# Output projections of a hybrid decoder trunk: the sums of squares run three groups behind the chunk instead of two, and root, scales and shifts one chunk later

**Profile.** One profiled execution on the slowest core, in us unless ns is written; L12 is line 12 of the kernel. 1 busy time (PEld: TensorE's weight loads), 2 busy tenths in 40 slices (PEclk: granted clock), 3 DMA queues, 4 the chain that ended last, 5 costly groups with the idle time before them and its releaser, 6 DMA issues.

```text
span 3125.5 us, 52488 instructions; the slowest of 8 cores (3119.4 to 3125.5 us)
## 1 busy us (share of the span) xinstructions
PE 2939.1 (94%) x18979; PEld 1543.6 (49%) x19120; DVE 1375.6 (44%) x2545; ACT 1147.3 (37%) x2057; POOL 231.5 (7%) x435
## 2 busy tenths in 40 slices
PE   3989999899999899999999999999999999999997
PEld 1555665556655466645655444444444344444443
DVE  2566414754145743176423464136422564146422
ACT  3455304443035632155322463135412463144411
POOL 1020100100000101010000010001000010010000
PEclk9999999999999999999999999999999999999999
DMA  9565874368623277543327734344444234434341
GB/s 191 90 104 94 143 129 75 61 108 142 123 43 67 49 132 132 94 82 55 82 41 149 156 62 85 72 84 78 78 75 74 43 61 86 80 74 88 68 81 54
DMA packets 53354, 280.27 MB, mean 90 GB/s; under 512 B 7888, under 2 KB 14464, under 8 KB 23920
## 3 DMA queue, kind: packets, MB, share of 16 engines
q0 software_dynamic: 36944, 250.56, 45.6%
q1 hardware_dynamic: 16160, 26.34, 3.1%
HBM read 506.72 MB, written 13.24 MB: 166 GB/s over the span
## 4 chain that ended last, share of the span: by engine, by line
PE 83%; DVE 6%; issue 4%; ACT 4%; DMA 2%; POOL 1%; DVEq 0%; ACTq 0%; POOLq 0%; SPq 0%
PE ps L417 75%; PE ps L375 2%; PE ps L471 2%; PE ps L448 1%; DVE tmpn L955 1%; DMA ring<-w_ada 1%; ACT h L699 1%; PE ps L400 1%; DVE x L984 1%; DVE acc L1077 1%; POOL acc L1395 1%; ACT sq L667 0%; DVE tmpn L1256 0%; DVE x L1304 0%; PE ps L594 0%
## 5 line engine op out<-in xcount | busy, mean ns | idle before, releaser
L417 PE MATMUL ps<-h,ring 128*128 128x384 bf16 (+1 forms) x7295 | 1390.3, 349 | 30.1 <-DVE aext L1106 13.0
L417 PEld LDWEIGHTS ps<-h,ring 128*128 128x128 bf16 x7360 | 714.6, 98 | 661.0 <-issue 54.2
L417 PE MATMUL ps<-fbuf,wide 128*128 128x384 bf16 (+1 forms) x5076 | 963.8, 347 | 2.4
L417 PEld LDWEIGHTS ps<-fbuf,wide 128*128 128x128 bf16 x5120 | 499.3, 98 | 441.5 <-issue 1.9
L1277 DVE TENSOR_TENSOR fbuf<-tmpw 128x384 bf16<-128x384 f32 (+1 forms) x640 | 395.7, 622 | 507.5 <-ACT tmpw L873 507.5
L667 ACT ACTIVATE sq<-x 128x384 bf16<-128x384 f32 (+1 forms) x344 | 190.5, 561 | 981.8 <-DVE x L984 949.7
L873 ACT ACTIVATE tmpw<-ps 128x384 f32<-128x384 f32 (+1 forms) x640 | 338.7, 532 | 556.9 <-PE ps L417 554.5
L984 DVE SCALAR_TENSOR_TENSOR x<-ps,modsP,x 128x256 f32<-128x256 f32 (+2 forms) x320 | 203.0, 641 | 678.4 <-PE ps L417 678.4
L699 ACT ACTIVATE h<-tmpn,modsP 128x512 bf16<-128x512 f32 (+2 forms) x320 | 191.2, 634 | 54.5 <-DVE tmpn L955 52.8
L955 DVE SCALAR_TENSOR_TENSOR tmpn<-x,modsP,rs 128x384 f32<-128x384 f32 (+2 forms) x304 | 180.6, 634 | 67.2 <-ACT rs L675 50.2
L375 PE MATMUL ps<-sq,onesM 128*128 128x384 bf16 (+1 forms) x342 | 122.1, 361 | 62.3 <-ACT sq L667 62.0
(11 more groups left out here) (128 smaller groups left out, 1550.0 us busy)
## 6 DMA issues: line engine op xcount, KB each, us to landing
ring<-w_ff POOLq DMA_DIRECT2D x64, 1024.0 KB, 10.3
wide<-w_ff POOLq DMA_DIRECT2D x64, 1024.0 KB, 10.0
ring<-w_ada POOLq DMA_DIRECT2D x48, 1024.0 KB, 10.7
ring<-w_even POOLq DMA_DIRECT2D x28, 1024.0 KB, 11.7
ring<-w_odd POOLq DMA_DIRECT2D x24, 1024.0 KB, 9.7
x<-x_b POOLq DMA_DIRECT2D x3, 1536.0 KB, 38.4
y_b<-x SPq DMA_DIRECT2D x3, 1536.0 KB, 9.4
xahead<-x_b POOLq DMA_DIRECT2D x4, 1024.0 KB, 6.9
```

Of the source, the lines that this page charges most:

```text
L417: mm = pe.matmul(t[:, 0:n], wt[:, k, oc * 128:(oc + 1) * 128], src[:, k, o:o + n], start=(k == 0), stop=(k == nk - 1))
```

**Old kernel.**

| what | value |
|---|---|
| time, median of 3 runs | 3129.37 us (3128.93 to 3130.06) |
| profiled execution, its own time | 3127.05 us |
| span of its slowest core | 3125.5 us (all cores 3119.4 to 3125.5) |
| TensorE matmuls, busy | 2939.1 us, 94% |
| VectorE, busy | 1375.6 us, 44% |
| ScalarE, busy | 1147.3 us, 37% |
| GpSimd, busy | 231.5 us, 7% |
| chain that ended last | TensorE 83%, VectorE 6%, issue 4%, ScalarE 4%, DMA 2% |

**Reference program.**

```python
for l in range(DEPTH):                       # DEPTH = 4, D_MODEL = 1024
    sh1, sc1, g1, sh2, sc2, g2 = modulation(c, l)
    h = modulate(rmsnorm(x, norm_g[l, 0]), sh1, sc1)
    y = even_mixer(h, ...) if l % 2 == 0 else odd_mixer(h, ...)   # ends in  (...) @ w_out
    x = x + g1[:, None, :] * y
    h = modulate(rmsnorm(x, norm_g[l, 1]), sh2, sc2)
    x = x + g2[:, None, :] * (jnp.square(jax.nn.relu(h @ w_ff1[l])) @ w_ff2[l])
# rmsnorm(x, g) = x * rsqrt(mean(x*x) + EPS) * g;  modulate(x, sh, sc) = x * (1 + sc) + sh
```

**Patch.** The sum of a chunk's squares now stands behind the group three chunks later, and the last three sums of a projection, not two, fall among the MLP's first groups. The root of a segment comes after the square of the next segment's third chunk instead of its second, and its scales and shifts each one chunk later; in the MLP likewise one group later. The number of PSUM banks and of buffers for squares stays.

```diff
--- before.py
+++ after.py
@@ -34,6 +34,7 @@
 NRING = 5
 NSQ = 3
 LAG = 4
+SQLAG = 3
 
 
 R_NG = 0
@@ -427,7 +428,7 @@
                     for oc in range(4):
                         gemm(b, wslot("out", b, l, g), oc, s, ("out", b, l, s, 4 * g + oc), src,
                              mixer=l if g == 0 and oc == 0 else None)
-                        i = 8 * s + 4 * g + oc - 2
+                        i = 8 * s + 4 * g + oc - SQLAG
                         if i >= 0:
                             stat_mm(b, 2 * l + 1, i // 8, i % 8)
 
@@ -602,8 +603,8 @@
                         pe.wait_ge(*wfull("f1", b, l, oc // 4))
                     gemm(b, wslot("f1", b, l, oc // 4), oc % 4, s, ("f1", b, l, oc, s), h,
                          hni=2 * l + 1 if oc == 0 else None)
-                    if s == 0 and oc < 2:
-                        stat_mm(b, 2 * l + 1, LAST[b], 6 + oc)
+                    if s == 0 and oc < SQLAG:
+                        stat_mm(b, 2 * l + 1, LAST[b], KC - SQLAG + oc)
             if with_ada:
                 ada(l + 1, 0)
                 ada(l + 1, 1)
@@ -704,10 +705,10 @@
             for s in segs(b):
                 for k in range(KC):
                     square(b, ni, s, k)
-                    if s > 0 and k == 1:
+                    if s > 0 and k == 2:
                         rsqrt(b, ni, s - 1)
-                    if s > 0 and 2 <= k < 6:
-                        shift(b, ni, s - 1, 2 * k - 4, 2 * k - 2)
+                    if s > 0 and 3 <= k < 7:
+                        shift(b, ni, s - 1, 2 * k - 6, 2 * k - 4)
 
         def conv_tail(b, l, j):
             for s in segs(b):
@@ -871,10 +872,10 @@
                 t, full = ps.drain(("f1", b, l, oc, s), ("rl", b, l, oc, s))
                 act.wait_ge(*full)
                 act.activation(out=tmpw[i % 3][:, 0:n], in_=t[:, 0:n], func=AF.Relu).then_inc(*inc("rl", b, l, oc, s))
-                if i == 1:
+                if i == 2:
                     rsqrt(b, 2 * l + 1, LAST[b])
-                if 2 <= i < 4:
-                    shift(b, 2 * l + 1, LAST[b], 4 * i - 8, 4 * i - 4)
+                if 3 <= i < 5:
+                    shift(b, 2 * l + 1, LAST[b], 4 * i - 12, 4 * i - 8)
             ni = 2 * l + 2
             for i, (g, s) in enumerate(f2_order(b)):
                 square(b, ni, s, g)
@@ -989,8 +990,8 @@
             for s in segs(b):
                 for k in range(KC):
                     residual(b, l, ni, 2, s, k, ("out", b, l, s, k))
-                    if s > 0 and 2 <= k < 6:
-                        scale(b, ni, s - 1, 2 * k - 4, 2 * k - 2)
+                    if s > 0 and 3 <= k < 7:
+                        scale(b, ni, s - 1, 2 * k - 6, 2 * k - 4)
 
         def conv_add(b, l, j):
             for s in segs(b):
@@ -1276,8 +1277,8 @@
                 r = tmpw[i % 3]
                 dve.tensor_tensor(out=fbuf[:, oc, o:o + n], in0=r[:, 0:n], in1=r[:, 0:n], op=ALU.mult).then_inc(
                     *inc("f", b, l, oc, s))
-                if 1 <= i < 3:
-                    scale(b, 2 * l + 1, LAST[b], 4 * i - 4, 4 * i)
+                if 2 <= i < 4:
+                    scale(b, 2 * l + 1, LAST[b], 4 * i - 8, 4 * i - 4)
                 if more and oc % 4 == 3 and s == LAST[b] and oc >= 7:
                     if oc == 7:
                         ada(l + 1, 0)
```

**Outcome.** Run time went down by 0.5%.

The changed kernel is faster: its time is 0.995 of the time before (95% interval 0.9935 to 0.9966). The medians of all 22 runs are 3120.41 us after and 3129.2 us before. All eight cores gained: their spans are 3099.9 to 3108.4 us, 3105.0 in the mean, against 3121.9 in the mean before. The profiled execution took 3109.96 us.

The account below looks back on a forecast made before the run. TensorE was taken to bound the kernel, losing time waiting for ScalarE's squares. First waits 12 us and later waits 5.5 us gave 17.5; with 10 us of slow groups about 27 us, so 3102 us, range 3095 to 3113.

Parts of the forecast that it names:

- The first waits: Output projections: one more group ahead of each first sum shrinks the eight first waits by 12 us.
- The later waits of block 0: Second segment of block 0's projections: one group of slack shortens the backlog once a projection, 5.5 us in all.
- Nothing is lost: Block 1's last segment: the MLP needs h some 0.6 us after the last, later shift, so no loss.
- The slow groups after the first wait: Groups behind each projection's first wait run slower, losing 14 us in eight; 10 us counted as won back.
- way to the other side: Projections: squares wait for TensorE, last shifts too late for MLP, 2 us lost each beyond gains, 3145 us; slower: 0.02.

**Why the prediction was right in direction and too large.**

The forecast was 3102 us, 27 us faster. The kernel became about 18 us faster, 3111 us against 3129 us (ratio 0.995, interval 0.9935 to 0.9966). Two steps of the forecast failed: it booked 10 us of recovered clock, of which 3.9 us were kept, and it put the MLP's waits for h at nothing, where 4.4 us came up.

**The main cause.** The gain comes from the first wait of each output projection. TensorE waits there for the first chunk's squares, whose time is set by the mixer's end on ScalarE and VectorE (in layer 1 of block 0 VectorE is at the mixer until 598.44 us, and the first sum starts at 600.19 us; in layer 2 of block 1 ScalarE is at it until 2527.58 us, and the sum starts at 2528.24 us), and the longer lag lets it do one more group of useful matmuls ahead of that wait. On core 6, the slowest before, the eight first waits fell from 23.8 to 9.9 us, in the mean of the eight cores from 24.2 to 11.2 us. With the lag of three put into the first segment alone, and nothing else moved, the kernel took 0.9944 of before; the whole change takes 0.995. With the whole change but a lag of two in the first segment it took 1.0004.

**The first waits, forecast 12 us: right.** They shrank by 13.9 us on core 6 and by 13.0 us in the mean of the eight. The assumption was that the square does not come earlier and that TensorE gains just one group. In layer 1 of block 0 the first sum stands 7.2 us after the start of the first group before (592.95 to 600.19) and now (589.15 to 596.36).

**The later waits of block 0, two in the second segment of each projection, forecast 5.5 us: right in kind and nearly in size.** They fell from 15.4 to 10.6 us in four projections, 4.8 us.

**"Nothing is lost" at the MLP: wrong, 4.4 us.** The prediction looked at the last segment's h, which the MLP needs late, and found it just in time; that was so. It overlooked the h of the segment before it. In block 1 there are only two segments, so the first segment's shifts lie between the last segment's chunks, and the MLP's first group reads that h the moment the projection ends. One chunk later, the last pair of shifts came too late: 0.82 and 0.29 us of wait in each of four projections. TensorE's waits for h in the projections and MLPs rose from 1.2 to 5.6 us. With the MLP's part of the change put back alone these waits stayed, 5.6 us in 11; with the projection's root, scales, shifts and later sums in their old places they were back at 1.2 us. The later sums are not what delays h: the first segment's last sum was done at 1831.70 us, and ScalarE came to the root behind the third chunk's square, at 1833.07 us. Block 0 has a middle segment in between and shows no such wait. So the later waits' 4.8 us were paid back with 4.4 us. The prediction had such late shifts as its way to the other side, at 2 us a projection in all eight and by squares that wait for a free buffer; ScalarE's squares wait for TensorE no longer than before (26.8 us in 3 waits, 27.0 us in 3 before), and the loss was 1.1 us in four projections.

**The slow groups after the first wait, forecast 10 us: the mechanism right, the net size wrong.** Before, the granted clock behind the first wait was 0.56 and 0.62 in the two projections looked at, a mix of the two levels 1.2 and 2.4 GHz, after TensorE had been idle 3.18 and 2.62 us. After waits of 1.85 and 0.90 us it is 1.00. Eight spare matmuls put into the old first wait, with the square coming no earlier, kept the clock at 1.00 as well and made the kernel 0.9981 of before: so it is TensorE's standing idle in that wait that brings the fall. The Trainium skill (TensorE: Matmul & The Clock Gate, "What's actually happening") states that the clock follows how busy TensorE was recently, and has two levels. These stretches agree. The length of one wait does not decide alone: on all cores together, the granted clock of the 3 us from the first sum on was under 0.95 in 47 of 64 projections before and in 8 of 64 after, and in the changed kernel five waits of 1.89 us were followed by 0.58 to 0.68 and four others of that length by 1.00. The prediction took each first wait for a certain fall, 14 us in eight, and counted 10 us of that as won. By all 8 cores the loss in the projections was 11.1 us and fell to 4.9, so 6.2 us came back, and elsewhere in the kernel the loss rose from 8.1 to 10.4 us: 3.9 us net in place of 10.

**The sum.** On core 6 the waits give 13.9 + 4.8 - 4.4 = 14.3 us; with the clock's 3.9 us, a mean of the eight cores, that is 18.2 us. The idle time elsewhere rose by 2.0 us. The eight spans fell by 16.9 us in the mean. Of the 27 us forecast, the missing part is 4.4 us of the MLP's wait and about 6 us of clock; 1.2 us more than forecast came from the other waits.

**Left open.** Why the clock falls more often elsewhere in the faster kernels is not shown. That loss is 10.4 to 13.8 us in all five traces after a change and 8.1 us before, and 11.8 us in the kernel that was no faster; each is one execution, so part of it may be scatter.

**What to carry to other kernels.**

When an operation is placed later in an engine's order, list every reader of what it makes, block by block: the shape with the fewest segments has the least time between the last write and the first read, and here it was there that the slack ran out. Where a wait's end is set by other engines, useful work put ahead of it is gained nearly one for one: here one group of 1.3 to 1.7 us shortened a wait of 3.18 us by 1.33 us and one of 2.62 us by 1.72 us. Test the places of such a change one by one; here a lag longer in the first segment alone gave the whole gain, and the rest of the change paid for itself and no more. Do not book a recovered clock in full: count on how many cores and places it falls, and allow for some of it being lost again elsewhere, as in the traces here.

**What was not expected of the hardware.**

- A fall of TensorE's clock can be bought off with useless work: eight spare matmuls inside each first wait, about 12 us of extra work over the eight projections, cut the loss there from 11.1 to 3.9 us, and the kernel was 0.19% faster (interval 0.04 to 0.33%).
- The same waits do not always bring a fall. On core 6, before the change, the 3.12 us gap in block 1, layer 1 was followed by a group of 1.89 us, full speed, and the 3.12 us gap in block 1, layer 3 by one of 2.98 us. The row of the first sum is missing in both places, so the gap holds it too:

```profile
2158.41 1.89 PE L417 MATMUL ps<-mog,ring 128*128 128x512 bf16 x8 [3.12 <-ACT sq L667]
2856.07 2.98 PE L417 MATMUL ps<-mog,ring 128*128 128x512 bf16 x8 [3.12 <-ACT sq L667]
```
